# Sample pages with the two rows of a key group side by side, turned by 128x128 pass-through turns

### What is the reference?

```python
def nsa_compress(rows, pe, w1, w2):            # rows (B, L, G, dh), G = 2, dh = 64
    nb = L // NSA_BLOCK                        # NSA_BLOCK = 64
    blk = rows.reshape(B, nb, NSA_BLOCK, G, dh) + pe[:, None, :]
    flat = jnp.transpose(blk, (0, 1, 3, 2, 4)).reshape(B, nb, G, NSA_BLOCK * dh)
    hid = jax.nn.silu(jnp.einsum('bngf,fe->bnge', flat, w1))
    return jnp.einsum('bnge,ed->bngd', hid, w2)

# nsa_sample: rows = past pages (page_table) and the new row; PAST_LEN 512, PAGE_SIZE 128, 8 samples
k_cmp = nsa_compress(rows[:, :, 0], pe[0], w1[0], w2[0])
v_cmp = nsa_compress(rows[:, :, 1], pe[1], w1[1], w2[1])
```

### What was edited?

The samples' pages are loaded by two transfers each, one per key group, so that the two rows of a pair lie side by side in a 128-column block; one 128x128 pass-through turn of a block then replaces two matmuls that each wrote 64 rows. The semaphore of a job counts eight transfers in place of four. Pages come to the same buffers as before.

```diff
--- before.py
+++ after.py
@@ -255,7 +255,9 @@
         AUG = sb("AUG", [P, 8, TT])
         XTR = twin("XTR", [P, TT])
         XT = sb("XT", [P, TT])
+        NATR = twin("NATR", [P, NQ * 512])
         NAT = sb("NAT", [P, NQ * 512])
+        VWR = twin("VWR", [P, NQ * P])
         VW = sb("VW", [P, NQ * P])
         KWR = twin("KWR", [P, 4 * P])
         KW = sb("KW", [P, 4 * P])
@@ -395,18 +397,18 @@
         gbc = OB[:, 6144:7168]
         g_row, one_row = OB[0:1, 7168:8192], OB[0:1, 8192:8192 + P]
 
-        def pair_slot(q):
-
-
+        def pair_slot(q, nat_=None, pp_=None, vw_=None):
+
+            nat_, pp_, vw_ = nat_ or NAT, pp_ or PP, vw_ or VW
             if q < 12:
-                where = NAT[:, 1024 + q * 256:1024 + (q + 1) * 256]
+                where = nat_[:, 1024 + q * 256:1024 + (q + 1) * 256]
             elif q < 16:
-                where = PP[:, (q - 8) * 256:(q - 7) * 256]
+                where = pp_[:, (q - 8) * 256:(q - 7) * 256]
             elif 20 <= q < 28:
-                where = NAT[:, (q - 20) * 512 + 256:(q - 19) * 512]
+                where = nat_[:, (q - 20) * 512 + 256:(q - 19) * 512]
             else:
-                where = VW[:, q % 4 * 256:(q % 4 + 1) * 256]
-            return where.rearrange("p (r c) -> p r c", r=2)
+                where = vw_[:, q % 4 * 256:(q % 4 + 1) * 256]
+            return where
 
         w1s = PP[:, :].rearrange("p (s j e) -> p s j e", s=4, j=4)
         HS = KW[:, 0:2 * R_ALL].rearrange("p (a r) -> p a r", a=2)
@@ -860,13 +862,12 @@
             def pair_job(n, kind):
 
                 out = job_a() if n % 2 == 0 else job_d()
-                pe.wait_ge(s_pair[n], 64 * (kind + 1))
+                pe.wait_ge(s_pair[n], 128 * (kind + 1))
                 for a in range(2):
                     q = 16 * kind + 2 * n + a
                     for g in range(2):
-                        for r in range(2):
-                            last = mm(out[r * DH:(r + 1) * DH, (2 * g + a) * P:(2 * g + a + 1) * P],
-                                      pair_slot(q)[:, r, g * DH:(g + 1) * DH], ident[:, :], start=True, stop=True)
+                        last = tr(out[:, (2 * g + a) * P:(2 * g + a + 1) * P].bitcast(F32R),
+                                  pair_slot(q, NATR, PPR, VWR)[:, g * P:(g + 1) * P], identr[:, :])
                 last.then_inc(s_TA if n % 2 == 0 else s_TD, 1)
                 mark["pair", kind, n] = (s_TA, nA[0]) if n % 2 == 0 else (s_TD, nD[0])
 
@@ -2300,8 +2301,10 @@
                     sp.wait_ge(sem_, val)
                 for a in range(2):
                     pg = page(NPG * n + 2 * half + a)
-                    src = c_nsa[0, bass.ds(pg, 1), :, kind, :, :].rearrange("o (j r) g d -> (o j) r (g d)", r=2)
-                    sp.dma_start(pair_slot(q)[a * DH:(a + 1) * DH], src).then_inc(s_pair[n], 16)
+                    for g in range(2):
+                        src = c_nsa[0, bass.ds(pg, 1), :, kind, g, :].rearrange("o (j r) d -> (o j) r d", r=2)
+                        dst = pair_slot(q)[a * DH:(a + 1) * DH, g * P:(g + 1) * P].rearrange("p (r d) -> p r d", r=2)
+                        sp.dma_start(dst, src).then_inc(s_pair[n], 16)
 
             def load_w1(n):
                 kind, c = n // 8, n % 8
```

### What did one profiled run look like?

One profiled execution on the slowest core, in us unless ns is written; L12 is line 12 of the kernel. 1 busy time (PEld: TensorE's weight loads), 2 busy tenths in 40 slices (PEclk: granted clock), 3 DMA queues, 4 the chain that ended last, 5 costly groups with the idle time before them and its releaser, 6 DMA issues.

```text
span 772.1 us, 15246 instructions
## 1 busy us (share of the span) xinstructions
PE 732.2 (95%) x5768; PEld 626.5 (81%) x5768; DVE 361.0 (47%) x732; ACT 273.6 (35%) x616; POOL 180.6 (23%) x186
## 2 busy tenths in 40 slices
PE   4999999998999999999999999999999999999995
PEld 3999868996778999899966777899887888877773
DVE  5742364415772301222556777459632237533344
ACT  7422354223673302211155677611122227211211
POOL 5046650243120420320231122325212220000000
PEclk9999999999999999999999999999999999999999
DMA  9423200352403555122410000013335677565521
GB/s 286 130 76 100 59 28 9 78 162 89 191 2 115 170 161 174 38 61 77 136 43 5 1 3 1 2 29 101 96 101 161 188 215 229 168 195 188 186 82 59
DMA packets 101738, 81.00 MB, mean 105 GB/s; under 512 B 9999, under 2 KB 95262, under 8 KB 101595
## 3 DMA queue, kind: packets, MB, share of 16 engines
q1 hardware_dynamic: 101664, 80.04, 34.3%
q10 hardware_dynamic: 2, 0.00, 0.0%
HBM read 70.39 MB, written 13.87 MB: 109 GB/s over the span
## 4 chain that ended last, share of the span: by engine, by line
PE 80%; SPq 4%; ACT 4%; DVE 3%; issue 3%; DMA 3%; POOL 2%; POOLq 0%; ACTq 0%; DVEq 0%
PE PS L651 16%; PE PS L653 16%; PE PS L652 15%; PE PS L829 6%; PE PS L783 5%; PE PS L894 5%; PE PS L805 4%; ACT PP L1375 1%; SPq L2445 1%; DVE PP L1664 1%; PE PS L1118 1%; POOL WL L2142 1%; DMA PP<-in_cache_mem_kv 1%; PE PS L833 1%; PE PS L1028 1%
## 5 line engine op out<-in xcount | busy, mean ns | idle before, releaser
L651 PE MATMUL PS<-HH,WH 128*128 128x344 f32 (+1 forms) x752 | 257.2, 342 | 2.7 <-ACT OB L1273 0.7
L653 PE MATMUL PS<-HH,WL 128*128 128x344 f32 (+1 forms) x752 | 251.2, 334 | 0.0
L652 PE MATMUL PS<-HL,WH 128*128 128x344 f32 (+1 forms) x752 | 250.9, 334 | 0.0
L651 PEld LDWEIGHTS PS<-HH,WH 128*128 128x128 f32 x752 | 142.5, 189 | 13.3 <-issue 3.4
L652 PEld LDWEIGHTS PS<-HL,WH 128*128 128x128 f32 x752 | 142.7, 190 | 5.9 <-issue 0.5
L653 PEld LDWEIGHTS PS<-HH,WL 128*128 128x128 f32 x752 | 142.5, 190 | 5.8
L2140 POOL TENSOR_TENSOR WH<-WR,onesc 128x1024 fp32r<-128x1024 f32 x31 | 60.7, 1957 | 323.4 <-PE PS L653 200.0
L2142 POOL TENSOR_TENSOR WL<-WR,WH 128x1024 fp32r<-128x1024 f32 x31 | 76.7, 2474 | 2.4
L1385 ACT ACTIVATE PP<-PP,stat 128x640 f32<-128x640 f32 (+4 forms) x60 | 52.9, 887 | 13.8 <-DVE stat L1664 13.8
L1273 ACT ACTIVATE AUG<-PS 128x512 f32<-128x512 f32 (+3 forms) x73 | 43.1, 592 | 27.7 <-PE PS L805 27.6
L805 PE MATMUL PS<-identr,PR 128*128 128x128 f32 x472 | 49.5, 250 | 2.7 <-DVE AUG L1719 1.2
(11 more groups left out here) (369 smaller groups left out, 942.6 us busy)
## 6 DMA issues: line engine op xcount, KB each, us to landing
WR<-in_w_in SPq DMA_DIRECT2D x26, 512.0 KB, 5.1
PP<-in_nsa_w SPq DMA_DIRECT2D x16, 512.0 KB, 4.8
OB<-in_x_prompt SPq DMA_DIRECT2D x8, 512.0 KB, 4.8
out<-NAT SPq DMA_DIRECT2D x2, 2048.0 KB, 7.8
PP<-in_cache_fox_kv SPq DMA_DIRECT2D x32, 128.0 KB, 2.2
WR<-in_x_prompt SPq DMA_DIRECT2D x8, 512.0 KB, 4.2
out<-PP SPq DMA_DIRECT2D x8, 512.0 KB, 2.9
out<-in_state_nsa_win SPq DMA_DIRECT2D x1, 4088.0 KB
```

Source lines behind the costliest of these rows:

```text
L651: mm(out, lhs[0], rhs[0], start=(k == 0), stop=False)
L652: mm(out, lhs[0], rhs[1], start=False, stop=False)
L653: return mm(out, lhs[1], rhs[0], start=False, stop=(k == KC - 1))
```

### How long did it take before?

| what | value |
|---|---|
| time, median of 3 runs | 776.39 us (775.08 to 781.14) |
| span of the profiled execution | 772.1 us |
| mean granted TensorE clock | 0.994 |
| TensorE matmul busy | 732.2 us (95%), 5768 instructions |
| TensorE weight load busy | 626.5 us (81%) |
| VectorE, ScalarE, GpSimd busy | 361.0, 273.6, 180.6 us |
| DMA | 81.00 MB in 101738 packets, 9999 of them under 512 B |
| chain that ended last | TensorE 80%, SyncE issues 4%, ScalarE 4%, VectorE 3%, DMA 3% |

### What was expected?

TensorE was taken as busy nearly throughout, but fed here by SyncE's issues and GpSimd's weight split. The terms 13 + 5 + 1.5 - 5.5 gave +14 us, so 790 us, range 781 to 797.

### Did it help?

Change in run time: +3.4%.

The changed kernel takes 803.83 us (median of 4 runs, 802.67 to 805.27) against 776.67 us for the kernel before: ratio 1.034, 95% interval 1.031 to 1.037. It is slower by 27 us; the forecast was +14 us and its range ended at 797 us.

What follows compares the result with a forecast made beforehand.

Steps and rivals of the forecast that it cites:

- The page loads are on the path, and an added issue becomes stall one for one: SyncE's list ahead of the weight tile at 62.46 us: 24 added page issues delay TensorE's projection, all of it stall.
- About 0.55 us for the second issue: Each page load on SyncE becomes two; the second costs about 0.55 us, as the page number is read once.
- The term of 13 us: Ahead of the weight tile at 62.46 us: 24 added issues at 0.55 us, 13 us later, all stall.
- 5 us at the compression weights: 16 page loads before the weights of 278.13 us: 9 us later, less part of a gap and early landing; 5 us.
- 1.5 us for a page job that already waits: A page job on TensorE that already waits for its transfer adds 1.5 us.
- 5.5 us back from the shorter turns: TensorE's 16 page jobs: shorter turns save 9.4 us, of which stall and evictions leave 5.5 us.
- The rival, that the second issue hides in the reading of the next page number: SyncE is no later and the shorter turns stand alone: about 767 us; chance 0.06 for faster by over 1%.

### Why the forecast had the direction and missed the size

The measured outcome, +27 us (803.83 against 776.67), is the doubled page transfers standing in SyncE's one list ahead of weights that TensorE needs sooner, with the clock that TensorE loses behind those waits. With the same 128 transfers and the same turns in another order the kernel took 774.99 us.

- **"The page loads are on the path, and an added issue becomes stall one for one": right.** With the second transfer of each of 24 pages ahead of it, the weight tile went out 19.3 us later (81.77 for 62.46 us), and the projection behind it started 18.6 us later (90.71 for 72.10), as the tile landed in 4.41 us for 5.07.
- **"About 0.55 us for the second issue": the step that failed first.** The forecast counted the issue's own 0.54 us and nothing between two issues, since the page number is read once. The two issues of one page stand 0.72 us apart, and the 24 added issues took 18.6 us, 0.77 each. The term of 13 us was 18.6. Part of the distance is register work that each issue has of its own: SyncE's trace has 128 FUSED_REGOPS (median 42 ns) and 128 MOVEs (29 ns) for the pages, where it had 64 of each. What fills the rest is open.
- **"5 us at the compression weights": too small, by the same spacing.** The wait was 7.7 us. The 16 added issues took 11.6 us and not 9; the gap of 2.3 us ahead of those weights and a landing ahead of use took up 3.9 of them, close to the 4 that the forecast allowed.
- **The sum had no term for the clock: the second failure.** After waits of 9.9, 8.3 and 7.7 us the next matmuls ran at half the clock, 1.2 of 2.4 GHz (granted 0.50 from 77.00 to 81.80, from 90.70 to 94.00 and from 315.00 to 319.00 us). The loss behind the first wait vanished in the second one; behind the second, 72 matmuls took 13.60 us for 11.40, and behind the third 64 took 11.53 us for 8.85. That is 4.9 us on the path that the sum left out. The Trainium skill's "TensorE: Matmul & The Clock Gate" (Part 1: The HAM clock gate) says that the engine runs at 1.2 GHz after an idle stretch; the trace agrees, with granted clocks of 0.50 behind the waits. The turns are no part of it: with them alone the mean granted clock of the profiled execution was 0.994, as before.
- **"1.5 us for a page job that already waits": 2.6** (its wait went from 1.2 to 3.8 us).
- **"5.5 us back from the shorter turns": about right.** With one transfer per page and the new turns (a kernel that does the same work on blocks that hold one row of both key groups, so that its compressed values are not the reference's) the span fell by 5.7 us and the time was 771.03 against 778.27 us (ratio 0.991). Two page jobs take 0.92 us for 1.97. With the new transfers and the old matmuls the kernel took 810.64 us, 6.8 more than with both (5.2 by the ratios to the kernel before beside each).

The terms measured: 18.6 + 7.7 + 2.6 of waits and 2.2 + 2.7 of clock are 33.8 us; the span grew by 29.5, so 4.3 us came back, by difference, which fits the worth of the turns less what the stall hides. Against the forecast of +14 the span is off by 15.5 us (the medians by 13): 5.6 in the issues ahead of the weight tile, 4.9 in the clock, 2.7 at the compression weights, 1.1 at the page job and 1.2 in what the turns gave back. All five lie on the same side, so nothing evened out.

The rival, that the second issue hides in the reading of the next page number, fell: the list became longer by all of it. The pieces of 256 bytes, which the forecast did not price, are no part of the loss that any run shows: with half pages in pieces of 512 bytes the kernel took 809.87 us, no less than the change, a page landed in 2.1 us either way, and the order that took 774.99 us has the pieces of 256 bytes. The Trainium skill's "DMA: Bandwidth & Descriptors" (Specifications) puts the smallest transfer at line rate at 512 bytes; no run here shows that smaller pieces cost this kernel time. In the chain of waits ahead of the late weight tile stand SyncE's issues and register work, one behind the other, and no transfer of a page.

### What carries over to other kernels?

When one engine issues all transfers, price a change in the number of transfers by the spacing of issues in the timeline (0.72 to 0.77 us here, with 0.54 of issue), not by the issue's own duration, and multiply by how many stand ahead of each transfer that somebody waits for. A wait that leaves TensorE idle can cost the clock of the work behind it as well, as those of 7.7 to 9.9 us did here: look for a stretch in the trace at either level and add it to the sum. A gain can still be kept by ordering the list: beside one transfer per page, the same doubled transfers cost 33 us in one order and 4 us in another. The gain itself is small here: 774.99 us is 0.3% below the kernel before (ratio 0.997), and the turns with one transfer per page, which do not give the layout that is needed, only 0.9%.

### What was not expected of the hardware?

An issue of a half page, 64 pieces of 512 bytes on 32 partitions, took SyncE longer than one of 128 pieces of 256 bytes on 64 partitions: 572 ns against 537 in the median. The length of the pieces does not explain it: a whole page in 128 pieces of 512 bytes on 64 partitions took 537 ns in the kernel before. Whether it is the 32 partitions is not shown. In the trace most of the step from 803.83 to 809.87 us is seen where SyncE is waited for: the weight tile behind 48 such issues went out at 84.58 us in place of 81.77, and the wait for the compression weights was 10.6 us in place of 7.7. The 35 ns on each of 48 issues are 1.7 of those 2.8 us, so some of it stays open.
